# Prefix and mixing stage in one block, with two handover semaphores in place of the barrier

## What was changed

Both stages share one block and one set of semaphores, which is cleared once, with one barrier, behind the mixing stage. `Handover` has two semaphores. `kv_made` is raised by TensorE at the end of each of the two key/value banks, and ScalarE waits for it before it evacuates that bank. `y_done` is raised by VectorE with the last piece of `y`, and ScalarE and SP wait for it ahead of their first work of the mixing stage. TensorE and VectorE go from one stage to the next in the order of their programs. The tiles keep their places: those of the mixing stage still lie over those of the prefix stage.

```diff
--- before.py
+++ after.py
@@ -74,6 +74,13 @@
         self.engine.wait_ge(self.semaphore, self.count)
 
 
+class Handover:
+
+
+    def __init__(self, phase):
+        self.kv_made, self.y_done = (phase.semaphore("handover_" + what) for what in ("kv_made", "y_done"))
+
+
 def refine_root(dve, link, mean, root, aux):
 
     link(dve.tensor_tensor(aux, root, root, ALU.mult))
@@ -173,7 +180,7 @@
 HALO_COLS = 2 * P
 
 
-def prefix_phase(nc, a, const, stream, banks, experts, halo_h, rstd_col, y_own, bias, rel_row_dram, own_sum_dram):
+def prefix_phase(nc, phase, block, handover, a, const, stream, banks, experts, halo_h, rstd_col, y_own, bias, rel_row_dram, own_sum_dram):
 
 
 
@@ -181,7 +188,7 @@
 
 
     name = "prefix"
-    ctx = Phase(nc)
+    ctx = ExitStack()
     with ctx:
         def sb(what, shape, dt=F32):
             return ctx.enter_context(nc.sbuf_tensor(f"{name}_{what}", shape, dt))
@@ -190,7 +197,7 @@
             return ctx.enter_context(nc.psum_tensor(f"{name}_{what}", shape, F32))
 
         def sem(what):
-            return ctx.semaphore(f"{name}_{what}")
+            return phase.semaphore(f"{name}_{what}")
 
         two = range(2)
         DEPTH = 4
@@ -272,8 +279,6 @@
 
         def bank(n):
             return flat((odd_banks if n % 2 else banks)[:, :, :])
-
-        block = ctx.enter_context(nc.Block())
 
         @block.sync
         def _(sp):
@@ -417,8 +422,10 @@
                 pe.wait_ge(evacuated, WIDE - 1)
                 stream.wait(pe, 0)
                 for k in blocks:
-                    pe.matmul(banks[:, b, :], halo_h[:, k, b * P:(b + 1) * P], stream.columns(0, k), start=(k == 0),
-                              stop=(k == KD - 1))
+                    mm = pe.matmul(banks[:, b, :], halo_h[:, k, b * P:(b + 1) * P], stream.columns(0, k), start=(k == 0),
+                                   stop=(k == KD - 1))
+                if blocks[-1] == KD - 1:
+                    mm.then_inc(handover.kv_made, 1)
 
             def multiply_as_it_comes():
 
@@ -876,7 +883,9 @@
                 dve.sem_inc(off_added, 1)
                 dve.wait_ge(y_started, TILES_PER_GROUP * (g + 1))
                 out = y_own[:, g * HALF:(g + 1) * HALF]
-                dve.tensor_tensor(out, out, from_state[:], ALU.add)
+                ins = dve.tensor_tensor(out, out, from_state[:], ALU.add)
+                if g == GROUPS - 1:
+                    ins.then_inc(handover.y_done, 1)
 
             def make_rel_row():
                 dve.wait_ge(row_made, 1)
@@ -985,7 +994,7 @@
         engine.dma_start(flat(self.w_ple), a["w_ple"]).then_inc(self.arrived, 16)
 
 
-def mix_phase(nc, a, const, stream, banks, experts, halo_h, rstd_col, y, bias, x1, mixed, x_t):
+def mix_phase(nc, phase, block, handover, a, const, stream, banks, experts, halo_h, rstd_col, y, bias, x1, mixed, x_t):
 
 
 
@@ -1091,10 +1100,9 @@
 
             return o + 1 - MADE_BEFORE
 
-        block = ctx.enter_context(nc.Block())
-
         @block.sync
         def _(sp):
+            sp.wait_ge(handover.y_done, 1)
             sp.dma_start(sink[:], a["attn_sinks"].partition_broadcast(P)).then_inc(small_in, 16)
             for dst, what in ((qk_gain, "qk_norm_g"), (y_gain, "ssm_norm_g")):
                 sp.dma_start(dst[:], a[what]).then_inc(small_in, 16)
@@ -1282,7 +1290,9 @@
 
             def take(o):
 
-                if o >= MADE_BEFORE:
+                if o < MADE_BEFORE:
+                    act.wait_ge(handover.kv_made, o + 1)
+                else:
                     act.wait_ge(product, made(o))
                 kind = OUTPUTS[o][0]
                 source = banks[:, o % 2, :]
@@ -1390,6 +1400,7 @@
                 act.wait_ge(y_logged, 1)
                 act.activation(y_root[:], y_root[:], ACT.Exp, scale=-0.5).then_inc(y_rooted, 1)
 
+            act.wait_ge(handover.y_done, 1)
             take(0)
             take(1)
             split_own()
@@ -2142,9 +2153,12 @@
         sb("behind_bias", [P, KD * HALF - Q_HEADS * KEYS_SEEN])
         banks = ctx.enter_context(nc.psum_tensor("banks", [P, 2, HALF], F32))
         experts = ExpertInputs(nc, ctx, halo_h)
-        prefix_phase(nc, a, const, stream, banks, experts, halo_h, rstd_col, y, bias, rel_row, own_sum)
-        x_t = sb("x_t", [P, KD, P])
-        mix_phase(nc, a, const, stream, banks, experts, halo_h, rstd_col, y, bias, x1, x2, x_t)
+        with Phase(nc) as phase:
+            handover = Handover(phase)
+            block = phase.enter_context(nc.Block())
+            prefix_phase(nc, phase, block, handover, a, const, stream, banks, experts, halo_h, rstd_col, y, bias, rel_row, own_sum)
+            x_t = sb("x_t", [P, KD, P])
+            mix_phase(nc, phase, block, handover, a, const, stream, banks, experts, halo_h, rstd_col, y, bias, x1, x2, x_t)
         peer_phase(nc, a, const, stream, banks, experts, x1, x_t, x2, out, stored)
 
 
```

## The program it belongs to

```python
h = rms_norm(x, norm_mix_g)
q, k, v, z, xbc, dt_raw, g_att, g_ssm = split(h @ w_in)
o_att = window_attention(q, k, v, ...) @ w_o_attn
y = ssd_scan(silu(causal_conv(xbc)), softplus(dt_raw + dt_bias), ...) + d_skip * xs
o_ssm = (grouped_rms_norm(y * silu(z)) * norm_g) @ w_o_ssm
x = x + (sigmoid(g_att) * o_att + sigmoid(g_ssm) * o_ssm) @ w_out
x = x + peer(rms_norm(x), ...)            # 8 heads, 16 experts each, rows gathered
x = x + (p @ w_ple) * sigmoid(rms_norm(x) @ w_ple_gate)
```

## Where the time went without the edit

| what | before |
| --- | --- |
| time, median of 3 runs | 922.28 us (919.21 to 924.43) |
| profiled execution: its own time | 925.23 us |
| profiled execution: span of the slowest core (core 4) | 923.7 us |
| spans of the 8 cores | 913.7 to 923.7 us |
| TensorE matmul busy | 775.7 us (84%) |
| VectorE busy | 565.5 us (61%) |
| ScalarE busy | 282.4 us (31%) |
| GpSimd busy | 211.3 us (23%) |
| mean granted TensorE clock of the cores | 0.923 to 0.936 |

### Its profile

The page is one execution under the profiler, slowest core; times in us unless marked ns, Lnnn a source line. Parts: engine busy times, 40 slices in busy tenths (PEclk is TensorE's granted clock), DMA queues, the critical chain, the costliest instruction groups (busy, mean ns, idle before and its releaser), DMA issues. The chain is left out here.

```text
span 923.7 us, 10199 instructions; the slowest of 8 cores (913.7 to 923.7 us)
## 1 busy us (share of the span) xinstructions
PE 775.7 (84%) x3098; PEld 508.6 (55%) x3098; DVE 565.5 (61%) x1006; ACT 282.4 (31%) x495; POOL 211.3 (23%) x190
## 2 busy tenths in 40 slices
PE   7999999999999989999883748776778767777687
PEld 6677888888888746657662314242333324223235
DVE  5578586675666636667747456465556565575564
ACT  6252331312212135757521212131211222222423
POOL 0315320200200000000003224334333333334460
PEclk8999999999999999999997779899988888877899
DMA  7740242201200747969999899999999999999992
GB/s 213 185 138 24 76 154 98 69 29 41 69 23 1 221 144 265 293 227 322 322 352 298 287 320 348 325 342 324 336 331 333 332 326 325 334 318 317 336 326 97
DMA packets 32054, 212.93 MB, mean 231 GB/s; under 512 B 4624, under 2 KB 6256, under 8 KB 13184
## 3 DMA queue, kind: packets, MB, share of 16 engines
q0 software_dynamic: 20448, 138.04, 45.1%
q1 hardware_dynamic: 11408, 74.23, 24.4%
q10 hardware_dynamic: 144, 0.00, 0.0%
HBM read 211.69 MB, written 0.57 MB: 230 GB/s over the span
## 5 line engine op out<-in xcount | busy, mean ns | idle before, releaser
L1811 PE MATMUL peer_expert_acc<-peer_rows,peer_diagonal 128*128 128x512 f32 x480 | 254.0, 690 | 117.8 <-ACT peer_diagonal L1890 117.8
L1714 POOL DMA_INDIRECT peer_rows<-in_peer_uv,peer_expert x120 | 142.3, 1186 | 487.3 <-DVE peer_expert L1962 246.5
L1811 PEld LDWEIGHTS peer_expert_acc<-peer_rows,peer_diagonal 128*128 128x128 f32 x480 | 104.0, 222 | 260.5 <-issue 260.5
L2014 DVE SCALAR_TENSOR_TENSOR peer_rows<-peer_rows,peer_h 128x1024 f32<-128x1024 f32 x128 | 154.6, 1225 | 113.4 <-DMA peer_rows<-in_peer_uv,peer_expert 105.9
L389 PE MATMUL banks<-split_input,prefix_w_hi 128*128 128x512 f32 x320 | 90.1, 402 | 3.3 <-ACT split_input L631 1.5
L389 PE MATMUL prefix_odd_banks<-split_input,prefix_w_hi 128*128 128x512 f32 x320 | 90.2, 404 | 0.0
L782 DVE SCALAR_TENSOR_TENSOR prefix_conv<-prefix_padded,prefix_taps,prefix_conv 128x1024 f32<-128x1024 f32 x60 | 80.3, 1338 | 6.3
L1883 ACT ACTIVATE peer_hidden<-peer_hidden 128x4 f32<-128x4 f32 (+1 forms) x44 | 9.0, 204 | 230.2 <-DVE peer_rows L2014 230.1
L389 PEld LDWEIGHTS banks<-split_input,prefix_w_hi 128*128 128x128 f32 x320 | 59.5, 190 | 18.9 <-issue 5.6
L389 PEld LDWEIGHTS prefix_odd_banks<-split_input,prefix_w_hi 128*128 128x128 f32 x320 | 60.2, 190 | 15.8 <-issue 2.0
L389 PE MATMUL banks<-split_input,prefix_w_lo 128*128 128x512 f32 x160 | 50.8, 399 | 0.1
(11 more groups left out here) (362 smaller groups left out, 1077.8 us busy)
## 6 DMA issues: line engine op xcount, KB each, us to landing
stream<-in_w_stream SPq DMA_DIRECT2D x23, 2048.0 KB, 11.5
prefix_w_raw<-in_w_xbc SPq DMA_DIRECT2D x20, 512.0 KB, 3.5
prefix_staging<-in_x_t SPq DMA_DIRECT2D x8, 512.0 KB, 6.3
prefix_staging<-in_w_xbc SPq DMA_DIRECT2D x4, 512.0 KB
prefix_staging<-scratch_own_sum POOLq DMA_DIRECT2D x4, 512.0 KB, 4.1
early_chunk<-in_w_stream SPq DMA_DIRECT2D x1, 2048.0 KB, 10.4
apart<-in_w_stream SPq DMA_DIRECT2D x1, 2048.0 KB, 16.4
peer_rows<-in_peer_uv,peer_expert POOLq DMA_INDIRECT x120, 10.6
```

Source lines behind the costliest of these rows:

```text
L1714: pool.indirect_dma_start(rows[:, r, :], None, a["peer_uv"], bass.IndirectOffsetOnAxis(ap=expert[:, slot:slot + 1], axis=0)).then_inc(gath ...
L1811: mm = pe.matmul(expert_acc[:, half, :], diagonal[:, slot % DIAGONALS, :], rows[:, slot % RING, D + half * HALF:D + (half + 1) * HALF], st ...
L2014: dve.scalar_tensor_tensor(out=u, in0=u, scalar=1.0, in1=h[:], op0=ALU.mult, op1=ALU.mult, accum_out=hidden[:, slot:slot + 1]).then_inc(do ...
```

## Timing with the edit

Run time stayed within half a per cent, down by 0.48%.

| what | kernel before | changed kernel |
| --- | --- | --- |
| time, median of 7 runs each | 922.95 us | 917.40 us |
| ratio after / before, 95% interval | | 0.9952 (0.9931 to 0.9973) |
| profiled execution: its own time | 925.23 us | 915.46 us |
| spans of the 8 cores | 913.7 to 923.7 us | 905.7 to 913.9 us |

The account below looks back on a forecast made before the run. The prediction took TensorE to bound the boundary between prefix and mixing stage. Closing its idle gap (3.6 us) and regaining clock (1.5 us) gave 5.1, say 5: 922.3 - 5 = 917.3 us, range 914.0 to 921.0.

Parts of the forecast that it names:

- TensorE bounds the boundary: Boundary of prefix and mixing stage: TensorE bounds it, running keep-warm products until 336.83 us and starting the first query output at 340.40.
- The whole idle time of 3.6 us closes: Same boundary: bank 0 is free by about 336.2 us, before keep-warm products end, so TensorE's 3.6 us gap closes.
- The clock gives back 1.5 us: First 3.6 us behind the gap: granted clock 0.58 there, 1.00 afterwards; (1 - 0.58) x 3.6 = 1.5 us of TensorE work.
- The engines behind it follow: Behind the gap: ScalarE and VectorE start about 3.9 us earlier; rest half at 342.1, needed about 344.0; loads move along.
- The sum: Gain at TensorE at the boundary: 3.6 + 1.5 = 5.1 us, say 5; 922.3 - 5 = 917.3 us.
- the other two terms: At the boundary: the closed idle gap, 3.6 us, and the clock regained behind it, 1.5 us.
- The rival, that the expert stage gives the gain back through its clock: Expert stage: clock settles 0.02 below 0.89 over 270 us, costing 6 us; time about 923.4 us; slower given 0.05.

## Looking back

### Why the prediction was right, and which of its terms were off

The main cause of the gain: TensorE no longer stands idle between the prefix and the mixing stage (3.57 us before, none after), and its clock no longer falls in that time. The two together shorten the stretch from the start of the keep-warm products to the second query output from 12.9 to 14.4 us down to 7.6 us on every core, 5.5 us in the median. The measured gain is 0.48% (0.27 to 0.69%), 922.95 to 917.40 us. The forecast was 917.3 us. It held a gain of over 0.5% the likelier (0.54, against 0.41 for less than that either way); the measured one lies just below, and its interval reaches to both sides of this border.

- **TensorE bounds the boundary: right.** With ScalarE, VectorE and the loads started as early as in the changed kernel, but TensorE held by 3.1 us of products that nobody reads, the mean span of cores 0 to 3 was 3.2 us longer (1.2 to 6.0). With TensorE idle instead, 4.2 us, it was 6.2 us longer (4.5 to 8.7), and the kernel was no faster than the one with the barrier (ratio 1.0018, 0.9986 to 1.0049).
- **The whole idle time of 3.6 us closes: right.** Forecast was that ScalarE would evacuate the first bank before TensorE's keep-warm products end. In the trace the table load starts 0.13 us after the last piece of `y`, and the first two evacuations run from 334.76 to 335.60 us; TensorE starts the output at 335.96. The part measured is 3.7 us.
- **The clock gives back 1.5 us: right in kind, too small in size.** The term was worked out from the slowest core alone, (1 - 0.58) x 3.6. On that core the trace gives 8.04 - 6.47 = 1.6 us and on four others up to 1.8, but on three of the eight 2.9 to 3.0, since after the same idle time of 3.57 us the clock stayed at one half for some 3 us on one core and for some 6 us on another. That the idle time is the cause is shown from both sides: with no barrier but 4.2 us of idle time the output took 8.0 to 9.5 us again, and with the barrier kept but TensorE busy behind it, it took 6.5 to 6.6 us at a granted clock of 0.99 to 1.00. The Trainium skill's page "TensorE: Matmul & The Clock Gate", Part 1, describes two states, half and full rate, and says that how busy the engine has been recently sets the gate. The traces of the first chip agree at this boundary: in stretches of 1 us behind the gap the clock reads 0.50, and then 1.00. On the second chip the measurement goes another way in the mixing stage: the clock also reads 0.81, with TensorE busy throughout.
- **The engines behind it follow: right, with less room than forecast.** The first rest half was to come at 342.1 us for a need at 344.0, so 1.9 us early. In the changed kernel it ends at 339.17 + 2.29 = 341.46 and TensorE starts the second output at 342.43, 1.0 us later. The forecast took the second output as due 344.0 - 335.55 = 8.45 us behind the start of the keep-warm products, and it came 7.58 us behind it. TensorE has no wait there, and from 343 to 440 us it is busy for 96.44 of 97 us.
- **One term was missing: the clearing of the semaphores.** The sum took the second barrier as unchanged. TensorE's idle time at the end of the mixing stage grew from 1.21 to 1.78 us, on all cores and in all kernels with the joined stages (1.79 on some), and stayed at 1.21 in the one that kept the first barrier. That the longer list of semaphores makes it is argued from this and wasn't tried by itself. It takes back 0.6 us and nearly cancels, in the median over the cores, what the other two terms were too small by (5.5 us measured, 5.1 in the sum). That the time then fell within 0.1 us of the forecast is luck, as the gain itself is known to 2 us only. On three of 32 cores traced with joined stages, all on the second chip, the clock also fell to one half behind this longer idle time and the products there took 5.3 to 5.4 us instead of 3.8; on the 16 traced with the first barrier in place none did. So the new cost can be larger than 0.6 us on a core.
- **The rival, that the expert stage gives the gain back through its clock: not seen.** From the last products of mixing to the end the cores took 443 to 449 us before and 442 to 447 after, in one profiled execution each. With the same kernel and its variants on the second chip it was 440 to 451. This scatter hides effects of 2 us either way, so a small gain or loss in that stage stays open. It isn't needed: the two boundaries give 4.9 us net, within the measured 2.5 to 6.4.

### What to carry to other kernels

A barrier between two stages costs the engine that bounds them more than the barrier: count its idle time up to its first real instruction (here 1.2 us of barrier, the rest a table load and two pieces of evacuation on another engine), and then read the granted clock in the stretch behind it, on all cores. If the barrier must stay, a few products that nobody reads, placed in the time in which TensorE would wait for others, kept the clock at full speed and shortened the boundary by 1.5 to 2.8 us; the time of the whole kernel doesn't show that much beyond its interval (ratio to the kernel without them 0.9988, 0.9959 to 1.0018). Where stages are joined, look at the next barrier too, since what was done at the removed one may be done there (here 0.6 us more, and on a few cores a fallen clock).

### What the runs showed of the hardware

- After the same idle time of 3.57 us of TensorE, the clock was at one half for different lengths of time on different cores: the output behind it took 8.04 to 9.50 us before the change and 6.46 to 6.47 after it. Idle times of 1.22 and 0.33 us in a row with 2.0 us of products between them were not followed by a fall.
- A shorter idle time can be followed by a fall too. Behind one of 1.78 us, which itself follows small products with a wait of about 0.6 us between them, 32 records took 3.81 us on most cores, as they did behind 1.21 us, but 5.44 us on two cores of the second chip (granted clock 0.51 over 3 us on one of them), and 31 records took 5.33 us on one core of the kernel in which more products held TensorE. Why it was these three isn't shown.
- The two chips differ by some 20 us (922.95 and 942.55 us for the kernel before). On the second the clock is not at full speed even in the mixing stage, where TensorE never stands idle: core 0 of the changed kernel shows

```profile
350.00:400.00 50.00, 50.00 (x193) 30.08 (x192) 32.03 (x59) 29.11 (x58) 0.00 (x0) 0.89 0.78 257
```

  against 1.00 in the same stretch on the first chip. A stretch of core 0 with the barrier kept and TensorE busy behind it shows the level that the clock fell to:

```profile
354.00:360.00 6.00, 6.00 (x24) 4.98 (x23) 2.67 (x7) 2.32 (x4) 0.00 (x0) 0.81 0.99 333
```

  The 0.89 above is a mean over stretches at 0.81 and at 1.00. TensorE's idle time doesn't explain that, and its cause stays open. The gain was the same on both chips (ratios 0.9952 and 0.9958).
- The table load took 1.28 us, and ScalarE's first evacuation began 1.30 us after it had started (333.46 to 334.76). The Trainium skill's page "ScalarE: Activation LUTs", section "What ACT_TABLE_LOAD costs", gives about 1283 ns for the load, which the trace confirms, and another 1380 ns for a drain, which makes a switch of about 2.66 us; the drain doesn't show here, where ScalarE was idle ahead of it.
